# Ten broadcast products: one fp32 product each, or two products in the rounded kind with a high and a low diagonal

**Profile.** The page is one execution under the profiler, slowest core; times in us unless marked ns, Lnnn a source line. Parts: engine busy times, 40 slices in busy tenths (PEclk is TensorE's granted clock), DMA queues, the critical chain, the costliest instruction groups (busy, mean ns, idle before and its releaser), DMA issues.

```text
span 1143.1 us, 15837 instructions
## 1 busy us (share of the span) xinstructions
PE 1117.8 (98%) x5146; PEld 896.6 (78%) x5146; DVE 826.1 (72%) x1170; ACT 555.4 (49%) x986; POOL 464.2 (41%) x405
## 2 busy tenths in 40 slices
PE   8999999999999989999999999999999999999996
PEld 7787766665888867888888888888888888888885
DVE  7784976674468899878787878787876757757555
ACT  6312687775223454545454545454554545533332
POOL 0185642322566046765676567655310202211000
PEclk9999999999999999999999999999999999999999
DMA  6610000104652126444544454445896565533341
GB/s 209 222 44 26 1 12 13 38 19 164 204 202 104 56 81 205 165 138 152 178 165 138 154 176 165 138 155 172 330 344 204 190 197 192 168 108 118 92 143 74
DMA packets 138431, 161.60 MB, mean 141 GB/s; under 512 B 8755, under 2 KB 105354, under 8 KB 133770
## 3 DMA queue, kind: packets, MB, share of 16 engines
q1 hardware_dynamic: 138080, 160.82, 42.0%
q10 hardware_dynamic: 298, 0.11, 0.0%
HBM read 115.55 MB, written 45.35 MB: 141 GB/s over the span
## 4 chain that ended last, share of the span: by engine, by line
PE 86%; DVE 10%; issue 2%; ACT 1%; POOL 1%; DMA 0%; DVEq 0%; SPq 0%; POOLq 0%; ACTq 0%
PE ps L298 26%; PE ps L299 26%; PE ps L300 26%; PE ps L869 2%; PE ps L850 2%; DVE WL L2050 1%; PE ps L711 1%; PE ps L861 1%; DVE XL L1727 1%; DVE SF L2149 1%; DVE SF L2157 1%; DVE WDHL L1907 1%; DVE col L1918 1%; DVE XT L1721 0%; DVE R L1900 0%
## 5 line engine op out<-in xcount | busy, mean ns | idle before, releaser
L298 PE MATMUL ps<-XH,WH 128*128 128x512 f32 x722 | 287.1, 398 | 0.8 <-DVE WL L339 0.5
L300 PE MATMUL ps<-XH,WL 128*128 128x512 f32 x722 | 281.2, 390 | 0.0
L299 PE MATMUL ps<-XL,WH 128*128 128x512 f32 x722 | 281.1, 389 | 0.0
L298 PEld LDWEIGHTS ps<-XH,WH 128*128 128x128 f32 x722 | 135.6, 188 | 32.4 <-issue 3.0
L299 PEld LDWEIGHTS ps<-XL,WH 128*128 128x128 f32 x722 | 135.7, 188 | 29.1 <-issue 2.2
L300 PEld LDWEIGHTS ps<-XH,WL 128*128 128x128 f32 x722 | 135.5, 188 | 28.5
L298 PE MATMUL ps<-GHL,WH 128*128 128x512 f32 x394 | 153.6, 390 | 0.8 <-DVE WL L2050 0.7
L300 PE MATMUL ps<-GHL,WL 128*128 128x512 f32 x394 | 153.3, 389 | 0.0
L299 PE MATMUL ps<-GHL,WH 128*128 128x512 f32 x394 | 153.3, 389 | 0.0
L334 ACT ACTIVATE WH<-WR 128x1024 fp32r<-128x1024 f32 (+3 forms) x45 | 45.5, 1011 | 138.7 <-PE ps L300 129.4
L1476 ACT ACTIVATE SF<-ps,col 128x512 f32<-128x512 f32 x88 | 68.2, 778 | 74.6 <-PE ps L300 65.6
(11 more groups left out here) (241 smaller groups left out, 2250.8 us busy)
## 6 DMA issues: line engine op xcount, KB each, us to landing
TL<-in_w_up SPq DMA_DIRECT2D x48, 256.0 KB, 3.6
s_scratch<-XT SPq DMA_DIRECT2D x11, 1024.0 KB, 4.7
XT<-in_w_down SPq DMA_DIRECT2D x11, 1024.0 KB, 6.5
t_scratch<-XT SPq DMA_DIRECT2D x11, 1024.0 KB, 3.8
WR<-t_scratch SPq DMA_DIRECT2D x44, 256.0 KB, 2.7
TL<-s_scratch SPq DMA_DIRECT2D x44, 256.0 KB, 2.9
WR<-in_w_up SPq DMA_DIRECT2D x40, 256.0 KB, 3.5
WR<-in_w_down SPq DMA_DIRECT2D x33, 256.0 KB, 3.7
```

The costliest lines, as they stand in the source:

```text
L298: pe.matmul(out, wh, xh, start=first, stop=False, skip_group_check=skip)
L299: pe.matmul(out, wh, xl, start=False, stop=False, skip_group_check=skip)
L300: return pe.matmul(out, wl, xh, start=False, stop=last, skip_group_check=skip)
```

**Timings so far.**

| | us |
|---|---|
| median of 3 runs | 1148.1 (1147.04 to 1148.65) |
| profiled execution | 1144.88 |
| its span on the core | 1143.1 |
| TensorE busy | 1117.8 (98%) |
| VectorE busy | 826.1 (72%) |
| ScalarE busy | 555.4 (49%) |
| GpSimd busy | 464.2 (41%) |

**Task.**

```python
def _rmsnorm(x, g):
    xf = x.astype(jnp.float32)
    y = xf * lax.rsqrt(jnp.mean(xf * xf, axis=-1, keepdims=True) + EPS)
    return (y * g.astype(jnp.float32)).astype(x.dtype)
...
    h = _rmsnorm(x, norm1) @ w_in
...
    q = jnp.einsum('bsr,rhd->bshd', _rmsnorm(c_q, q_a_norm), w_q_b)
    kv = jnp.einsum('bsr,rhd->bshd', _rmsnorm(c_kv, kv_a_norm), w_kv_b)
...
    up = _dwconv3(_rmsnorm(x, norm2) @ w_up, conv_w, conv_b)
...
    g = jax.nn.sigmoid(_rmsnorm(x, norm3) @ w_ple_gate + b_ple_gate)
```

**Modification.** Each of the ten diagonals is written twice, in the rounded kind: a high part (the scaled identity, rounded as it is written) and a low part (the scaled identity minus the high part). The broadcast becomes two products with rounded ones as weights, high and low, added in the same bank. The parts have no buffer of their own: `diag_pair` places them in operands that are free at that time. TensorE waits for both parts before the first of its two products. `diag` stays as it was for its other use in attention.

```diff
@@ -108,6 +108,7 @@
         diag = sb("diag", [P, TT, P])
         edge = sb("edge", [P, 4, 2 * PAD])
+        ones_r = sb("ones_r", [P, P], F32R)
@@ -293,6 +294,18 @@
+        def diag_pair(q):
+
+            if q < B_Q:
+                pair = (CHL[:, 0, 2, 1, :], CHL[:, 1, 2, 1, :])
+            elif q < B_X2:
+                pair = (CHL[:, 0, 0, 1, :], CHL[:, 1, 0, 1, :])
+            elif q < B_X3:
+                pair = (GHL[:, 1, 0, 0, :], GHL[:, 1, 0, 1, :])
+            else:
+                pair = (WDHL[:, 0, 0, S:2 * S], WDHL[:, 0, 1, S:2 * S])
+            return pair
+
@@ -707,8 +720,10 @@
             def spread(q, bank):
 
-                pe.wait_ge(diag_ready, q + 1)
-                pe.matmul(ps[bank][:, :], ones[:, :], diag[:, :, :], start=True, stop=True).then_inc(rb_ready, 1)
+                hi, lo = diag_pair(q)
+                pe.wait_ge(diag_ready, 2 * q + 2)
+                pe.matmul(ps[bank][:, :], ones_r[:, :], hi, start=True, stop=False)
+                pe.matmul(ps[bank][:, :], ones_r[:, :], lo, start=False, stop=True).then_inc(rb_ready, 1)
@@ -1710,6 +1725,8 @@
             dve.memset(ones[:, :], 1.0).then_inc(consts_set, 1)
             dve.memset(col[:, HALF:HALF + 8], -0.5).then_inc(consts_set, 1)
+            dve.wait_ge(consts_set, 1)
+            dve.tensor_copy(ones_r[:, :], ones[:, :])
@@ -1753,8 +1770,14 @@
                 if q:
                     dve.wait_ge(rb_ready, q)
+                hi, lo = diag_pair(q)
                 for t in range(TT):
-                    ins = dve.tensor_scalar(diag[:, t, :], ident[:, :], col[:, R_COL + 4 * q + t:R_COL + 4 * q + t + 1], None, ALU.mult)
+                    ins = dve.tensor_scalar(hi[:, t * P:(t + 1) * P], ident[:, :], col[:, R_COL + 4 * q + t:R_COL + 4 * q + t + 1], None, ALU.mult)
+                ins.then_inc(diag_ready, 1)
+                dve.wait_ge(diag_ready, 2 * q + 1)
+                for t in range(TT):
+                    ins = dve.scalar_tensor_tensor(lo[:, t * P:(t + 1) * P], ident[:, :], col[:, R_COL + 4 * q + t:R_COL + 4 * q + t + 1],
+                                                   f32(hi[:, t * P:(t + 1) * P]), ALU.mult, ALU.subtract)
                 ins.then_inc(diag_ready, 1)
```

**Effect.**

| | before | after |
|---|---|---|
| median of eight runs each (range), us | 1147.06 (1145.55 to 1148.65) | 1152.51 (1150.09 to 1154.23) |
| profiled execution, us (span) | 1144.88 (1143.1) | 1151.87 (1150.1) |

What follows compares the result with a forecast made beforehand. TensorE was taken as the bound, busy 1117.8 of 1143.1 us. Terms: -4.1 + 0.3 + 0.1 + 2.4 + 3.2 + 1.4 = +3.3 us, on a median of 1148.1 giving 1151.4 us; range 1145.5 to 1155.5, 8 times in 10.

Steps and rivals of the forecast that it cites:

- TensorE's gain, -4.1: On TensorE, ten broadcasts each take 0.46 instead of 0.87 us, 0.41 us shorter: -4.1 us in all.
- Price of a low operation, 0.26 us, group 1.1: On VectorE, a low operation takes 0.26 us; a group of four with its wait takes 1.1 us where undisturbed.
- Product 0, +0.3: At the first broadcast, slack of 0.84 us against a 1.1 us low group and handover: +0.3 us (0.1 to 0.4).
- Products 1, 4, 5, 7, 8, 9 at nothing: At these six broadcasts, slack of 1.5 us or more covers the low group of 1.1 us: 0.
- Product 2, +0.1: Beside GpSimd's back-to-back additions, four low operations cost the old disturbed group's 2.47 us against slack 2.6: +0.1 us (0 to 0.8).
- Product 3, +2.4: Product 2's low-group delay is carried along in part and its own low group added: +2.4 us (0.2 to 3.5).
- Product 6, +3.2: No slack; low operations alternate with GpSimd's third and fourth additions, ending at 339.9 to 340.0: +3.2 us (0.9 to 3.4).
- VectorE keeps the turn: Rival: at product 6 VectorE holds its place for all four low operations, stall 1.1 us, no clock drop; 1146.0 us, chance 0.13.
- The clock, +1.4: TensorE's pause at product 6 drops its clock once, part possibly falling into the pause: +1.4 us (0 to 3.4).
- one case of 0.50: The forecast itself: stretches at products 2-3 and 6 both blocked, one clock drop; 1149.5 to 1153.5 us, chance 0.50.
- a remote one of 0.08: Rivals together at 0.08: backlog and two clock drops, upper ends giving +7.4 us, 1155.5 us; or no gain on TensorE, 1155.

Runs made afterwards that it cites:

- pair of runs with GpSimd held: GpSimd waits at products 2, 3 and 6 until the diagonals are written: in the whole change, ratio 0.9977; in the kernel before, 1.0012.
- the run that filled the pauses: The whole change plus unread transposes on TensorE ahead of its waits, 20 at product 3 and 38 at product 6; ratio 1.0014 against the kernel before.
- the run of the seven products: Rounded pairs only at products 0, 1, 4, 5, 7, 8, 9, the others left as in the kernel before; ratio 0.9987 against it.

**Why the prediction came out as it did.**

Forecast +3.3 us, measured +5.0. The mechanism was as forecast; the size of the clock's term was not. Term by term:

- **TensorE's gain, -4.1.** Held: 0.45 against 0.87 us per broadcast. The pair of runs with GpSimd held agrees, 4.0 us with product 0's wait in it, but to no better than 1.8 us.
- **Price of a low operation, 0.26 us, group 1.1.** Held: alone, starts 0.265 us apart (35.91 to 36.71 for three steps), group 1.14. The estimate of 194 ns from the Trainium skill ("VectorE: DVE Perf Modes", the errata table) came out 0.07 us low for this operation.
- **Product 0, +0.3.** Held: 0.38.
- **Products 1, 4, 5, 7, 8, 9 at nothing.** Held: no wait for the low part there.
- **Product 2, +0.1.** It was 0.5 (bounds 0 to 0.8). The old price of 2.47 us for a disturbed group was too small: 2.93 was measured. How much of the 0.46 us is the longer operation and how much the turns, no run separates.
- **Product 3, +2.4.** 2.2 in the profile of the change. A part was carried over from product 2 as forecast, by the subtraction above 1.3 to 1.8 us of it. How much is left depends on when TensorE arrives: 1.3 us were lost with products 2 and 3 rounded, nothing with product 3 alone. (The lower bound of 0.2 used 0.84 us for a quick low group, which no row gives; 4 x 0.20 + 0.06 is 0.86.)
- **Product 6, +3.2.** 3.3 measured, the low group ending behind GpSimd's third and fourth addition, as was counted (343.32 - 340.04 = 3.28). Holding GpSimd removed it. That the two engines block each other is what the Trainium skill says ("SBUF — State Buffer", Who interferes with whom), and the trace agrees. "VectorE keeps the turn" fell: the first low operation is recorded 0.03 us ahead of GpSimd's addition (340.08 and 340.11), yet it took 1446 ns and the addition 1.27 us, no more than alone. The Trainium skill has it in the same section that whoever issues first holds the pair; by the recorded starts this did not hold here. In the earlier trace rows it did, with 0.13 us of lead (L2072 at 336.67 against the addition at 336.80).
- **The clock, +1.4: the mis-sized term.** The prediction put one fall and an upper end of 3.4, with a second at product 3. Two came, at full size, 3.3 us; the run that filled the pauses gave back 3.4. The prediction let a part of the fall lie inside the pause. In the change's profile none did: the clock fell 0.5 us after the end of the pause at product 6 and 1.2 us after that at product 3. (With product 6 alone it fell 0.5 us before the end of the pause, at 339.78; that execution had no fall behind the old pause at 414 us, which helps to explain why the mean clock of that run is hardly below that of the kernel before.)

So the terms missed by 1.9 us on the clock, 0.4 on product 2, 0.1 each on products 0 and 6, and -0.2 on product 3: 2.3 together, +5.6 for +3.3 in the one profiled execution, where the runs measured +5.0. What was forecast as one case of 0.50 and a remote one of 0.08 lay between them: the stretches as in the first, the clock as in the second.

**What to carry to other kernels.**

Before an operation with two SBUF inputs is added ahead of a wait of the engine that bounds the kernel, look what GpSimd does in that stretch: a group of 1.1 us cost 3.2 us and, with the clock, 5. Ordering the two engines at that place (one wait) turned a change of +5.0 us into one of -0.3; at all three places, into -2.6; and giving the work to ScalarE, into -4.4. And when a tensor is added, put it last or compare TensorE's step before and after, since a shifted placement can outweigh what is being tried.

**What the runs showed of the hardware that was not expected.**

- **Placement in SBUF sets TensorE's step.** 320 bytes more ahead of the operands: 229.3 ns for 227.1; 384 bytes: 230.0, and 233 for the products that read `GHL`. The 512 bytes of `ones_r` did no harm (0.23 steps throughout; those 300 us hold 1320 products in the whole change and 1323 in the kernel before). Which address relation matters was not found.
- **The clock falls without a long pause too.** In the run of the seven products it fell at 376 us, right behind eight column sums of one column each and no wait above 0.2 us:

```profile
375.56 0.48 PE L316 MATMUL ps<-XH,WDHL 128*128 128x512 f32 x1
375.88 0.40 PE L317 MATMUL ps<-XL,WDHL 128*128 128x512 f32 x1
376.11 0.58 PE L318 MATMUL ps<-XH,WDHL 128*128 128x512 f32 x1
376.50 0.63 PE L316 MATMUL ps<-XH,WDHL 128*128 128x512 f32 x1
```

  It did so in some executions and not in others (at 56 us in six of the fourteen profiled kernels). The old pause of 2.1 us near 414 us had a fall behind it in nine of the fourteen, and product 3's in one (2.04 us) and none in another (2.03). So a fall behind a given pause is not certain, and what pauses cost is read from the mean over several executions. Each fall moves an execution by 1.6 us.
- **ScalarE beside GpSimd.** Its four scaled identities took 1.26 to 1.28 us beside GpSimd's additions, where groups of four of VectorE's took 2.2 to 3.5.
